# The convolution's token blocks beside the expert picks: 96 and 160 outputs in place of 128 and 128

## The chip, the cores and the metric

The kernel runs on one core of one Trainium2 chip. The metric is the device time of one execution in microseconds, lower is better. Each time given is a median over several runs; the traces come from one profiled execution.

## What is computed

The reference runs 256 tokens of width 1024 through two blocks and then through two layers of another kind (a gated feed-forward, a mixer, a second feed-forward each). Only the first two blocks matter here. Block one is attention and then an expert layer (PEER); block two is a convolution module and then an expert layer:

```python
a = h @ w_pw1 + b_pw1
a = a[..., :d] * sigmoid(a[..., d:])
a = conv31(a, w_dw, depthwise, padding 15) + b_dw     # 31 taps over the tokens
a = silu(layer_norm(a, g_ln, b_ln)) @ w_pw2 + b_pw2
h = h + g1 * a
# expert layer, 8 heads: the 16 best of 128 x 128 experts for every token and head
w = softmax(best 16 scores) * gelu(u[expert] . hb)
h = h + g2 * sum(w * v[expert])
```

Everything is float32. An output token of the convolution reads the 15 inputs to each side of it. The expert layers read, for each token, 128 rows of u and 128 rows of v from tables in HBM.

## The kernel before

The two expert layers run as one long phase, `gather`, with the whole convolution module between them put beside the picks. A pick is one gather: GpSimd fetches, for a wave of 32 tokens and 4 heads (128 partitions), one expert's u and v rows, 128 rows of 8 KB, 1.05 MB (L915). It goes into a ring of 10 pairs, 6 in `arena` and 4 in `held`; a pair is free again when TensorE has used its v. VectorE forms the dot product with u (L2515), ScalarE the gelu and a diagonal of 32 weights (L1191, L1197), TensorE adds weight times v to the sum of the wave in PSUM, two picks at a time (L1867). A wave is 32 picks, a layer 8 waves of 32 tokens, both layers 512 picks. A group is 16 picks; there are 32.

What each engine does between two picks is written out by hand in `gather_order`. A beat is a pick; for each of TensorE, ScalarE and VectorE a table lists the steps that follow the pick of a beat. Each engine works through its own list in order, and steps wait for each other through semaphores. For each group c there are steps at fixed beats: `scores` (TensorE and a copy of ScalarE), three parts of `choose` on VectorE, the last of which releases the gathers of the group, and `exps` on ScalarE (a softmax, for which an activation table is loaded and then the gelu's again). For each wave there are `rows` (its tokens turned) and `fold` (its sum added to `h_res`).

The convolution runs in two blocks of tokens, `GLU_COLS` for its inputs and `OUT_COLS` for its outputs. Each block b starts at the beat `CONV_BEATS[b]`, the beat at which the last fold that its inputs need is done, and goes through this chain, all in beats from that start:

- start to +3: squares, sum, normed input (`conv_squares`, `conv_sum`, `conv_shift`).
- +4 on: `pw1`, one chunk of 128 channels every 2 beats, two weight tiles each. From +7: `diags` and `taps`, four taps of a chunk in a beat, as products of TensorE with diagonals that ScalarE writes, for chunks 3 to 7 (until +48). From +13 to +43: `direct`, the same 31 taps of chunks 0 to 2 on VectorE, three instructions a beat (L2587).
- +48 to +53: `mean`, `var`, `var_root`, `spread`. Then `pw2`, one weight tile a beat for 8 beats, and `next_squares`, `next_sum`, `next_shift` (+64 to +67).
- +68 on: the queries of the second expert layer for the tokens of the block, 16 weight tiles, one every `QUERY_STEP[b]` beats.

`LATE_GROUPS` moves the scores and choose steps of a group to later beats: `LATE_GROUPS = {16: 8}` puts the scores of group 16, the first of the second layer, 8 beats later and its choose parts 4 beats later. SyncE loads the weight tiles (512 KB each) in the order in which TensorE uses them into 4 slots of `weights`. Products go to PSUM banks: taps have their own, scores and folds too, and the rest share three.

The parts of the order that the change touches:

```python
    for b, base in enumerate(CONV_BEATS):
        put("conv_squares", b, act=base)
        ...
            put("pw1", b, c, pe=glu + GLU_STEP * i, act=glu + GLU_STEP * i + 2, dve=glu + GLU_STEP * i + 3)
        ...
            beat = last + 20 + QUERY_STEP[b] * m
            put("query", 1, b, m, pe=beat, act=beat + 1)
```

Of the kernel before, what the change touches and what calls it, by code (L numbers as in the profile page):

```python
# [19 lines left out]
P = 128  # L20
D = 1024
KC = D // P
T = 256
# [7 lines left out]
TAPS = 31  # L31
# [27 lines left out]
GROUPS = WAVES * WAVE_GROUPS  # L59
WAVE_PICKS = WAVE_GROUPS * TOPK  # L60
PICKS = GROUPS * TOPK
GLU_COLS = [slice(0, 160), slice(160, 256)]
OUT_COLS = [slice(0, 128), slice(128, 256)]
WIDEST = 160
PW1_ORDER = [3, 0, 1, 2, 4, 5, 6, 7]
TAPPED = [3, 4, 5, 6, 7]
# [2 lines left out]
DIRECT_PART = 1  # L69
TAP_DIAGS = 8  # L70
GLU_SET = "gelu"
CONV_BEATS = (162, 258)
GLU_STEP = 2
DIRECT_BEATS = 31
QUERY_STEP = (1, 2)
LATE_GROUPS = {16: 8}
ARENA_PAIRS = 6
PAIR_RING = ARENA_PAIRS + 4
DIAGS = 8
# [7 lines left out]
ALL_GROUPS = LAYERS * GROUPS  # L87
QUERY_COLS = [[slice(0, 128), slice(128, 256)], OUT_COLS]
HELD_DONE = max(k for k in range(ALL_PICKS) if k % PAIR_RING >= ARENA_PAIRS) + 1
# [115 lines left out]
def gather_order():  # L205
# [3 lines left out]
    def put(what, *which, **beats):  # L209
        for engine, beat in beats.items():  # L210
            order[engine].setdefault(beat, []).append((what, *which))
# [21 lines left out]

    for b, base in enumerate(CONV_BEATS):
        put("conv_squares", b, act=base)
# [27 lines left out]
        for m in range(2 * H):  # L263
            beat = last + 20 + QUERY_STEP[b] * m
            put("query", 1, b, m, pe=beat, act=beat + 1)
    put("new_keys", 0, act=222)
    for c in range(2, ALL_GROUPS):
        beat = TOPK * (c - 1)
        late = LATE_GROUPS.get(c, 0)
        put("scores", c, pe=beat - 6 + late, act=beat - 4 + late)  # L270
# [183 lines left out]
def bass_two_blocks(nc, stream, mod_rows_in, c_rows, x_cols, ctx_cols, cols_in, const_in, tab_attn, tab_mix, rpb_windows, keys_in, gain_rows,  # L454
# [5 lines left out]
    with ExitStack() as ctx:  # L460
# [40 lines left out]
        def bank(pr):  # L501
            return ps[:, pr.bank, :]
# [4 lines left out]
        def col(name, k=0, n=1, rows=slice(0, P)):  # L507
            return cols[rows, COL[name][0] + k:COL[name][0] + k + n]
# [5 lines left out]
        def carve(sizes):  # L514
            at, got = 0, {}
            for name, n in sizes:
# [32 lines left out]
                  for name in ("ctx", "pt") for e in range(2)]  # L549
# [3 lines left out]
                   ("bv", TOPK), ("bp", TOPK), ("ab", 4 * TOPK), ("eq", 2 * TOPK * TOPK), ("res", 2 * TOPK), ("inv", 1),  # L553
                   ("idx", PICKS), ("gate", PICKS), ("raw", PICKS), ("act", PICKS), ("fold", 2 * HALF // 4),
                   ("diag", DIAGS * WAVE), ("y", HALF), ("uv", ARENA_PAIRS * 2 * D),
                   ("pad", KC * (T + TAPS - 1)), ("acc", KC * P), ("sqr", KC * WIDEST), ("sg", 2 * WIDEST),
                   ("tmp", 2 * P), ("taps", TAP_DIAGS * P)])
        sub_keys = R["keys"].rearrange("p (m n) -> p m n", m=2 * H)
        h_rows = R["hb"].rearrange("p (b n) -> p b n", b=2)
        pq = R["q"].rearrange("p (m t) -> p m t", m=2 * H)  # L560
# [37 lines left out]
        acc = R["acc"].rearrange("p (c t) -> p c t", c=KC)  # L598
# [162 lines left out]
        def wait_product(eng, pr, i=0, back=0):  # L761
            sems = tile_done if pr.on_tile else bank_ready
            eng.wait_ge(sems[pr.unit], pr.ready_per * i + (pr.ready - back * pr.ready_per))

        def wait_taken(eng, pr, i=0):
            eng.wait_ge(bank_taken[pr.bank], pr.use + pr.per * i)
# [17 lines left out]
        def landed(k):  # L784
# [8 lines left out]
        norm_cols = {"lat": slice(0, T), "ctx": slice(0, T), "first": QUERY_COLS[0][0], "late": QUERY_COLS[0][1],  # L793
                     "conv0": GLU_COLS[0], "next0": OUT_COLS[0], "conv1": GLU_COLS[1], "next1": OUT_COLS[1]}
        SQUARED = {"first": 0, "late": KC}
# [4 lines left out]
        def width(cols_of):  # L800
            return cols_of.stop - cols_of.start
# [126 lines left out]
        def _(act):  # L928
# [255 lines left out]
            def gather():  # L1184
# [65 lines left out]
                def conv_squares(b):  # L1250
                    for v in range(GLU_COLS[b].start // WAVE, GLU_COLS[b].stop // WAVE):
                        wait_taken(act, pl["fold", v])
                    square_block(f"conv{b}")
# [8 lines left out]
                def pw1(b, c):  # L1262
# [3 lines left out]
                    if n >= 2:  # L1266
                        act.wait_ge(gated_ready, n - 1)
                    cols_of = GLU_COLS[b]
                    t = sig[:, n % 2, 0:width(cols_of)]
# [18 lines left out]
                def tap_out(b, c):  # L1288
                    pr = pl["taps", b, c]
                    n = width(OUT_COLS[b])  # L1290
                    wait_product(act, pr)
                    taken(act.activation(acc[:, c, 0:n], bank(pr)[:, 0:n], ACT.Identity, bias=col("b_dw", c)), pr)

                def var(b):
                    n = width(OUT_COLS[b])
                    act.wait_ge(centred, 3 * b + 1)
                    act.activation(squares[:, :, 0:n], acc[:, :, 0:n], ACT.Square).then_inc(centred, 1)

                def var_root(b):
                    act.preload_act_table_set(ROOT_SET)  # L1300
                    inverse_root(pl["var", b], rstd[:, 0, OUT_COLS[b]], D)

                def spread(b):
                    act.wait_ge(centred, 3 * b + 3)
                    for c in range(KC):
                        act.activation(a_in[:, c, OUT_COLS[b]], acc[:, c, 0:width(OUT_COLS[b])], ACT.Silu,
                                       scale=col("g_ln", c), bias=col("b_ln", c)).then_inc(conv_act, 1)
# [243 lines left out]
        def _(pe):  # L1551
            def claim(pr, i=0):

                if pr.use > 1:
                    pe.wait_ge(bank_taken[pr.bank], pr.use - 1 + pr.per * i)
# [298 lines left out]
            def gather():  # L1854
# [80 lines left out]
                def pw1(b, c):  # L1935
                    pr = pl["pw1", b, c]
                    size = width(GLU_COLS[b])
                    claim(pr)
                    for e, t in enumerate(pl["t", "pw1", b, c]):
                        linear(t, bank(pr)[:, size * e:size * (e + 1)], lambda k: a_in[:, k, GLU_COLS[b]],  # L1940
                               chunks=FEEDS[f"conv{b}"] if e == 0 and c == PW1_ORDER[0] else None) \
# [247 lines left out]
        def _(dve):  # L2189
# [252 lines left out]
            def gather():  # L2442
# [118 lines left out]
                def pw1(b, c):  # L2561
                    n = KC * b + PW1_ORDER.index(c)
                    pr = pl["pw1", b, c]
                    size = width(GLU_COLS[b])
                    first = TAPS // 2 + GLU_COLS[b].start
# [576 lines left out]
```

## Time and profile before

| | |
|---|---|
| median of 3 runs | 2914.74 us (2914.03 to 2917.93) |
| the profiled execution | 2914.78 us, its span 2913.0 us |
| TensorE busy | 2210.0 us (76%) |
| VectorE busy | 1982.0 us (68%) |
| ScalarE busy | 1251.5 us (43%) |
| GpSimd busy | 662.3 us (23%) |
| DMA | 855.82 MB, mean 294 GB/s over the span |
| first and last pick's dot product | 355.4 and 1795.5 us |

Shares of the whole span say little here, since the stages have different limits. The profile's row of 40 slices (72.8 us each) and its windows are to be read beside each other: DMA share is the mean busy share of the 16 DMA engines and GB/s what they moved. In the rows of instructions a line like L1867 is a line of the kernel, "x16" the number of records, and the square brackets say how long the engine had been idle before and who released it. A matrix product in float32 leaves two records, so a tile of eight products has 16. PE is TensorE, DVE VectorE, ACT ScalarE, POOL GpSimd.

### The profile page before, as it was taken

To read this page: it belongs to the slowest core of one execution; us is meant where nothing else is said; L and a number is where in the kernel's file an instruction comes from. 1 tells how busy PE (TensorE), PEld (TensorE's weight loads), DVE (VectorE), ACT (ScalarE), POOL (GpSimd) and SP (SyncE) were. 2 spreads that over 40 slices of the span, in tenths; PEclk is the share of its full clock that TensorE was granted. 3 is DMA by queue.
4 is the path that set the end of the run, shared out by engine and by line. 5 is a ranking of instruction groups with operands and counts; after the bars stand their busy time and mean duration, and the time that the engine had idled before them with its cause. 6 is when DMAs were issued, how large, how long until landed. Compare 5 with 4: busy or idle time off the path is not lost. (4 is left out here: it accounts for less than half of the span.)

```text
span 2913.0 us, 39578 instructions
## 1 busy us (share of the span) xinstructions
PE 2210.0 (76%) x12890; PEld 1500.9 (52%) x12890; DVE 1982.0 (68%) x4304; ACT 1251.5 (43%) x3036; POOL 662.3 (23%) x600
## 2 busy tenths in 40 slices
PE   7988855544487577766444445999999999999998
PEld 3533733311174455544210112888758878885787
DVE  1886276677669556965776775777657777775677
ACT  3245232222357434653223333445444454464544
POOL 0420134444434333334444442000000000000000
PEclk9998977755598887888656555999999999999999
DMA  9970699999999999999999997665336656652564
GB/s 309 393 274 1 234 418 419 420 420 420 421 417 395 394 408 418 409 396 407 420 421 420 420 420 298 194 188 162 114 96 188 187 160 187 189 153 66 159 188 150
DMA packets 159304, 855.82 MB, mean 294 GB/s; under 512 B 17712, under 2 KB 17840, under 8 KB 92720
## 3 DMA queue, kind: packets, MB, share of 16 engines
q0 software_dynamic: 85392, 579.38, 48.5%
q1 hardware_dynamic: 72000, 261.73, 28.1%
q10 hardware_dynamic: 1760, 12.75, 1.3%
q8 instruction: 88, 1.44, 0.2%
q14 instruction: 64, 0.52, 0.0%
HBM read 852.73 MB, written 1.05 MB: 293 GB/s over the span
## 5 line engine op out<-in xcount | busy, mean ns | idle before, releaser
L915 POOL DMA_INDIRECT arena<-experts,arena x308 | 368.3, 1196 | 646.1 <-PE ps L1867 439.8
L1816 PE MATMUL ps<-a_both,w_hi 128*128 128x512 f32 x1408 | 503.0, 400 | 6.3 <-DVEq L2281 3.2
L1867 PE MATMUL ps<-arena 128*32 128x512 f32 x1232 | 236.9, 854 | 345.1 <-ACT arena L1197 337.6
L2515 DVE SCALAR_TENSOR_TENSOR arena<-arena 128x1024 f32<-128x1024 f32 x308 | 372.5, 1225 | 181.0 <-DMA arena<-experts,arena 171.6
L993 ACT ACTIVATE w_hi<-weights 128x512 fp32r<-128x512 f32 x528 | 333.4, 633 | 362.3 <-PE ps L1818 268.4
L2262 DVE TENSOR_TENSOR w_lo<-weights,w_hi 128x512 fp32r<-128x512 f32 x528 | 356.6, 690 | 164.7 <-ACT w_hi L993 153.0
L1818 PE MATMUL ps<-a_both,w_lo 128*128 128x256 f32 x1408 | 395.7, 281 | 0.0
L1191 ACT ACTIVATE arena<-arena 128x1 f32<-128x1 f32 x512 | 101.8, 199 | 616.3 <-DVE arena L2515 364.8
L2515 DVE SCALAR_TENSOR_TENSOR held<-held,arena 128x1024 f32<-128x1024 f32 x204 | 247.1, 1223 | 114.7 <-DMA held<-experts,arena 108.6
L1867 PE MATMUL ps<-held,arena 128*32 128x512 f32 x816 | 159.6, 867 | 212.2 <-ACT arena L1197 208.4
L915 POOL DMA_INDIRECT held<-experts,arena x204 | 237.5, 1164 | 334.2 <-PE ps L1867 298.0
L1816 PEld LDWEIGHTS ps<-a_both,w_hi 128*128 128x128 f32 x1408 | 265.2, 188 | 73.4 <-DVEq L2281 3.5
L1572 PEld LDWEIGHTS ps<-sq,weights 128*128 128x128 f32 x1792 | 243.8, 215 | 104.4 <-issue 88.4
L1572 PE MATMUL ps<-sq,weights 128*128 128x128 f32 (+2 forms) x1792 | 259.2, 307 | 35.3 <-DMA weights<-stream 28.8
L1867 PEld LDWEIGHTS ps<-arena 128*32 128x32 f32 x1232 | 33.6, 127 | 457.2 <-ACT arena L1197 421.6
L1818 PEld LDWEIGHTS ps<-a_both,w_lo 128*128 128x128 f32 x1408 | 266.6, 189 | 3.1
L1098 ACT ACTIVATE arena<-ps 128x512 f32<-128x512 f32 (+4 forms) x248 | 102.5, 422 | 236.8 <-PE ps L1572 130.5
L1197 ACT ACTIVATE arena<-gated,arena 128x32 f32<-128x32 f32 x512 | 165.4, 323 | 65.3 <-DVE gated L2504 17.3
L1867 PEld LDWEIGHTS ps<-held,arena 128*32 128x32 f32 x816 | 22.3, 128 | 284.1 <-ACT arena L1197 251.1
L1828 PE MATMUL ps<-w_hi,v_hi 128*128 128x512 f32 x352 | 139.7, 397 | 7.7 <-DVE v_lo L2668 7.7
L1828 PE MATMUL ps<-w_hi,v_lo 128*128 128x512 f32 x352 | 139.2, 396 | 0.0
L1828 PE MATMUL ps<-w_lo,v_hi 128*128 128x512 f32 x352 | 138.3, 393 | 0.0
(275 smaller groups left out, 3651.9 us busy)
## 6 DMA issues: line engine op xcount, KB each, us to landing
weights<-stream SPq DMA_DIRECT2D x497, 512.0 KB
arena<-mod_rows_in POOLq DMA_DIRECT2D x69, 512.0 KB, 9.0
mod_rows<-mod_rows_in POOLq DMA_DIRECT2D x11, 512.0 KB, 9.2
arena<-experts,arena POOLq DMA_INDIRECT x308
held<-experts,arena POOLq DMA_INDIRECT x204
arena<-gain_rows ACTq DMA_DIRECT2D x1, 3072.0 KB, 10.6
arena<-rpb_windows ACTq DMA_DIRECT2D x4, 512.0 KB, 15.6
arena<-keys_in ACTq DMA_DIRECT2D x2, 1024.0 KB, 9.4
```

The lines of the kernel that those rows point to most:

```text
L915: pool.indirect_dma_start(out=pair_of(k), out_offset=None, in_=experts[k // PICKS], in_offset=bass.IndirectOffsetOnAxis(ap=expert[:, at:at ...
L993: act.activation(w_hi[:, o % 2, part], weights[:, t.unit, part], ACT.Copy).then_inc(hi_ready, 1)
L1098: taken(act.activation(dst, src, ACT.Copy), pr)
L1191: act.activation(act_out[:, one], act_raw[:, one], ACT.Gelu).then_inc(gelu_done, 1)
L1197: act.activation(diag[:, k % DIAGS, :], gated_token(k), ACT.Copy, scale=act_out[:, one]) \
L1572: ins = pe.matmul(dst, wt(t, k, a, b), rhs(k), start=(k == 0), stop=(k == KC - 1))
L1816: pe.matmul(dst, w_hi[:, o % 2, cut], a_both[:, :, k, :], start=(k == 0), stop=False, skip_group_check=True)
L1818: ins = pe.matmul(dst[:, 0:T], w_lo[:, o % 2, cut], a_hi[:, k, :], start=False, stop=(k == KC - 1), skip_group_check=True)
L1828: ins = pe.matmul(ps[:, 2 * tb + half, :], v[:, b, at], w[:, o % 2, cut], start=(start and n == 0), stop=False, skip_group_check=True)
L1867: ins = pe.matmul(ps[first:first + WAVE, v % 2, :], diag[:, one % DIAGS, :], v_of(one, HALF * half, HALF * (half + 1)), start=(k % WAVE_PI ...
L2262: dve.tensor_tensor(w_lo[:, o % 2, part], weights[:, t.unit, part], w_hi[:, o % 2, part].bitcast(F32), ALU.subtract) \
L2515: dve.scalar_tensor_tensor(out=u, in0=u, scalar=1.0, in1=h_rows[:, v % 2, :], op0=ALU.mult, op1=ALU.mult, accum_out=act_raw[:, at:at + 1]) ...
```

## The change

The inputs of the two convolution blocks become 128 and 128 tokens (they were 160 and 96), the outputs 96 and 160 (they were 128 and 128). The first block needs only four waves for its inputs, so it starts at beat 130 in place of 162. The second block's queries come one a beat in place of one every two. Group 22, the first whose tokens now lie in the second block, gets its scores and choose steps later, as group 16 has them. Three buffers grow to the width of 160.

```diff
-GLU_COLS = [slice(0, 160), slice(160, 256)]
-OUT_COLS = [slice(0, 128), slice(128, 256)]
+GLU_COLS = [slice(0, 128), slice(128, 256)]
+OUT_COLS = [slice(0, 96), slice(96, 256)]
 WIDEST = 160
...
-CONV_BEATS = (162, 258)
+CONV_BEATS = (130, 258)
 GLU_STEP = 2
 DIRECT_BEATS = 31
-QUERY_STEP = (1, 2)
-LATE_GROUPS = {16: 8}
+QUERY_STEP = (1, 1)
+LATE_GROUPS = {16: 8, 22: 8}
...
-                   ("pad", KC * (T + TAPS - 1)), ("acc", KC * P), ("sqr", KC * WIDEST), ("sg", 2 * WIDEST),
-                   ("tmp", 2 * P), ("taps", TAP_DIAGS * P)])
+                   ("pad", KC * (T + TAPS - 1)), ("acc", KC * WIDEST), ("sqr", KC * WIDEST), ("sg", 2 * WIDEST),
+                   ("tmp", 2 * WIDEST), ("taps", TAP_DIAGS * P)])
```

## Rows read from the trace of the kernel before

**Rows 1.** The page's 40 slices of 72.8 us: DMA share in tenths, GB/s.
```profile
DMA  9970699999999999999999997665336656652564
GB/s 309 393 274 1 234 418 419 420 420 420 421 417 395 394 408 418 409 396 407 420 421 420 420 420 298 194 188 162 114 96 188 187 160 187 189 153 66 159 188 150
```
**Rows 2.** Windows: length, busy us (records) of five engines, TensorE clock, DMA share, GB/s.
```profile
355.00:800.00 445.00, 218.78 (x1576) 106.84 (x1576) 296.71 (x734) 134.93 (x420) 194.15 (x164) 0.67 1.01 420
...
1040.00:1095.00 55.00, 36.33 (x340) 24.56 (x339) 26.05 (x64) 15.58 (x56) 17.25 (x17) 0.91 1.02 417
...
1400.00:1780.00 380.00, 162.94 (x1032) 46.56 (x1032) 263.05 (x625) 110.87 (x349) 178.88 (x148) 0.56 1.01 420
```
**Rows 3.** Line 2515, the picks' dot products: ns min/median/max, first and last start.
```profile
L2515 DVE SCALAR_TENSOR_TENSOR arena<-arena x308: 1161/1226/1278, 355.4 to 1795.5; 128x1024 f32<-128x1024 f32 x154
```
**Rows 4.** Windows in which the DMA engines moved under 400 GB/s.
```profile
885.00:890.00 5.00, 4.91 (x30) 3.75 (x30) 4.29 (x11) 3.26 (x12) 3.24 (x3) 0.77 0.80 295
925.00:940.00 15.00, 13.15 (x94) 8.25 (x94) 14.61 (x35) 11.35 (x42) 8.02 (x6) 0.78 0.91 341
965.00:990.00 25.00, 17.66 (x128) 12.08 (x128) 10.74 (x22) 15.23 (x37) 10.20 (x9) 0.80 0.93 343
1020.00:1035.00 15.00, 13.14 (x83) 10.74 (x79) 11.95 (x22) 7.20 (x20) 8.41 (x5) 0.76 0.98 373
...
1230.00:1240.00 10.00, 9.37 (x81) 6.88 (x78) 10.00 (x25) 7.92 (x28) 6.03 (x5) 0.90 0.92 338
1270.00:1290.00 20.00, 17.00 (x128) 11.97 (x128) 6.34 (x13) 11.41 (x31) 6.07 (x6) 0.75 0.91 339
1320.00:1335.00 15.00, 13.27 (x112) 10.06 (x112) 11.62 (x21) 8.46 (x26) 9.96 (x7) 0.86 0.95 364
```
**Rows 5.** Timeline 1224 to 1231 us: start, us, engine, line, records, idle before.
```profile
1224.73 1.28 ACT L1221 ACT_TABLE_LOAD   x1
...
1226.26 1.28 ACT L1191 ACT_TABLE_LOAD   x1
...
1228.43 1.81 PE L1867 MATMUL ps<-arena 128*32 128x512 f32 x8 [3.43 <-ACT arena L1197]
...
1230.99 0.99 POOL L915 DMA_INDIRECT arena<-experts,arena  x1 [7.25 <-PE ps L1867]
```
**Rows 6.** Timeline of TensorE at full clock: pw1 tiles, taps, picks, a query tile.
```profile
838.76 4.53 PE L1572 MATMUL ps<-sq,weights 128*128 128x160 f32 x32
843.13 1.05 PE L1953 MATMUL ps<-arena 128*128 128x128 f32 x8
844.12 1.07 PE L1867 MATMUL ps<-arena 128*32 128x512 f32 x8
...
1141.67 3.71 PE L1572 MATMUL ps<-sq,weights 128*128 128x96 f32 x32
...
1335.95 2.05 PE L1572 MATMUL ps<-sq,weights 128*128 128x128 f32 x16
```
**Rows 7.** Timeline of TensorE after gaps: sums (L1578) and taps (L1953).
```profile
958.15 3.78 PE L1578 MATMUL ps<-arena,con 128*128 128x128 f32 x16 [6.31 <-ACT arena L1297]
...
1109.23 3.73 PE L1578 MATMUL ps<-arena,con 128*128 128x96 f32 x16
...
1221.21 3.78 PE L1953 MATMUL ps<-arena 128*128 128x128 f32 x16
...
1230.17 2.92 PE L1953 MATMUL ps<-arena 128*128 128x128 f32 x16
```
**Rows 8.** Groups of VectorE, 805 to 1335 us, by shape: busy us, mean ns, idle before.
```profile
L2447 DVE TENSOR_TENSOR sq<-h_res,rstd 128x1024 f32<-128x1024 f32 x2 | 2.5, 1226 | 5.2 <-ACT rstd L979 5.2
...
L2447 DVE TENSOR_TENSOR sq<-h_res,rstd 128x1280 f32<-128x1280 f32 x1 | 1.5, 1491 | 2.4 <-ACT rstd L979 2.4
```
**Rows 9.** Groups of ScalarE, 815 to 880 and 1115 to 1180 us, the input's shift.
```profile
L1232 ACT ACTIVATE sq<-sq,mod,gain 128x160 f32<-128x160 f32 x8 | 3.4, 505 | 0.0
...
L1232 ACT ACTIVATE sq<-sq,mod,gain 128x96 f32<-128x96 f32 x8 | 3.0, 451 | 0.0
```
**Rows 10.** Timeline of VectorE: the first step of the choice for group 16.
```profile
1071.98 0.49 DVE L2454 MAX8 arena<-arena 128x8 f32<-128x128 f32 x2 [14.29 <-issue]
```

## The prediction, made before the changed kernel ran

> **What bounds the kernel now.** The page comes first. Its row of GB/s stands at about 420 from the fifth slice to the twenty-third, with a few slices a little lower [rows 1]. The windows say it more sharply: from 355 to 800 us and from 1400 to 1780 us the DMA engines are at share 1.01 and move 420 GB/s, with VectorE busy for 67 and 69 per cent and TensorE for 49 and 43 [rows 2]. The picks run in that stretch, 512 gathers of 1.05 MB. Their first and last dot products stand at 355.4 and 1795.5 us [rows 3]. So the gather phase, 1440 of 2913 us, is a stream of bytes at 420 GB/s, and an engine's speed counts only where the stream runs dry. The change moves no byte (the same 120 weight tiles, the same picks), so it can only change the dry time.
>
> The reader is then to look for the dry time. Seven windows show under 400 GB/s [rows 4]. Dry time is length times (1 - GB/s / 420). In block 0: 5 x 0.298 = 1.5 us (885 to 890, call it A, behind the last pw1 tile), 15 x 0.188 = 2.8 us (925 to 940, B, the end of taps and direct taps), 25 x 0.183 = 4.6 us (965 to 990, C, mean to the first pw2), 15 x 0.112 = 1.7 us (1020 to 1035, D, the next norm to the first queries); together 10.6. In block 1: no A, then B 10 x 0.195 = 2.0, C 20 x 0.193 = 3.9, D 15 x 0.133 = 2.0; together 7.8. All of it is 18.4 us, 0.63 per cent of the time, and that is the most that any change of this kind could win.
>
> What makes it dry is a chain, shown here for B of block 1 and alike in the others: GpSimd issues no gather for 7.25 us because it waits for TensorE's pick product to free a pair of the ring; TensorE has waited 3.43 us for ScalarE's diagonal, and ScalarE had just loaded an activation table (1.28 us) for the softmax, with another behind it to go back [rows 5]. That all ten pairs and four weight slots are full by then I infer; nothing is left to move.
>
> **The change, part by part.** *Position.* Block 0's base goes from beat 162 to 130, 32 beats earlier, which is just one wave. Its choose, fold and rows steps repeat every 16 or 32 beats, so each conv step meets the same steps as before: direct taps at 143 to 173 (were 175 to 205), the last tap at 178 (210), next norm at 194 to 197, queries at 198 to 213 (230 to 245). Position alone I cost at nothing. The bound either way is the difference that two equal stages in two places show: C is 4.6 and 3.9, D 1.7 and 2.0 in blocks of the same 128 outputs, so 0.7 us either way.
>
> *Block widths in A.* In two beats of the pw1 stage TensorE does 2 tiles, 8 taps and two picks. A pair of tiles (32 records) takes 4.53 us at 160 columns and 3.71 at 96, one tile (16) 2.05 at 128; four taps (8 records, one beat's) take 1.05, a pair of picks 1.07. The records' ends reach over the next one's start (838.76 + 4.53 against 843.13: 0.16 us), which I take off a pair and half of it off the short ones: 4.37, 3.55, 1.98 a tile of 128 (3.96 a pair), 1.98 for the eight taps, 0.99 for the picks [rows 6]. The stream needs 2 x 1.05 MB + 2 x 0.52 MB = 3.15 MB / 420 = 7.5 us in that time. Block 0 before: 4.37 + 1.98 + 0.99 = 7.3 us, and A is 1.5. Block 1 before: 3.55 + 1.98 + 0.99 = 6.5 us, and A is 0. After: block 0 has 3.96 + 1.78 (taps of 96 at the pair's rate) + 0.99 = 6.7, block 1 has 3.96 + 2.19 (taps of 160) + 0.99 = 7.1. Between the two cases read, A becomes 0.4 and 1.1 us, as much as before. Net 0, ends -1.5 and +1.5.
>
> *Block widths in B.* VectorE is busy for 14.61 of 15 and 10.00 of 10 us there [rows 4]. An element costs it (1491 - 1226) / 256 = 1.04 ns [rows 8], so 32 columns on the three direct taps of a beat are 0.10 us. Of the 31 beats with direct taps (start +13 to +43) 9 lie in the pw1 stage (to +21), where the stream has the pace; in the other 22 VectorE sets it: 2.2 us off block 0, 2.2 us on to block 1. On block 1 comes TensorE at its lower clock (below): two groups of eight taps, 0.6 us each, half of it beside VectorE's work. B goes from 2.8 to 0.8 (it can't fall below nothing, so I credit 2.0) and from 2.0 to 4.8. Net +0.8, ends -1 and +3.
>
> *Block widths in C and D.* These are chains across engines with nothing beside them: the whole difference in length shows. VectorE: mean, spread and the normed product are 8 x n wide, 256 elements, 0.27 us each. ScalarE: a column costs (505 - 451) / 64 = 0.84 ns [rows 9]; a square of 256 more elements is 0.21 us, eight silu or shift instructions 8 x 32 x 0.84 ns = 0.21. TensorE: a sum or a tile of eight products costs 0.20 us per 32 columns at full clock. At half clock it is another matter. After TensorE has waited some us, the same 16 records of 128 columns take 3.78 us for 2.05 [rows 6, 7]: it runs at the lower of its two levels, 1.2 GHz for 2.4. There a sum over 96 columns took 3.73 us and one over 128 took 3.78 [rows 7]. So 96 wins nothing at that clock, and what limits both is not the columns. For 160 no row is all at the low clock. The bounds are nothing (as from 96 to 128) and columns in proportion, 3.78 x 32 / 128 = 0.95 us; at full clock the step from 128 to 160 is 4.37 / 2 - 1.98 = 0.21 us and twice that 0.42. I take 0.6, between the last two.
> Block 0 (96): C falls by 2 x 0.27 + 0.21 + 0.21 + 0.2 (the mean's sum, at full clock) = 1.15 us, D by 0.27 + 0.21 + 0.21 = 0.7. Block 1 (160): C grows by 1.15 + 0.6 (the variance sum) + 0.6 (the first pw2 tile) = 2.35, D by 0.7 + 2 x 0.6 = 1.9. Net +2.4 us, ends 0 (all symmetric) and +4.
>
> The Trainium skill has a rule on this. "TensorE: Matmul & The Clock Gate", section "Wait - 56ns, not 53.3ns?", gives the start-to-start time of matmuls as columns over 1.2 GHz when cold. By that rule 96 columns would be a quarter shorter at the low clock too, block 0 would win what block 1 loses, and the net of C and D would be 0. The two sums above disagree with it (3.73 against 3.78 us), and the forecast goes by them.
>
> *QUERY_STEP and LATE_GROUPS.* Block 1's 16 queries go at one a beat (326 to 341, were 326 to 356) and group 22 now needs block 1's queries, so its scores go from beat 330 to 338 and its choice to 341, 343 and 345. Block 0 did just this before: queries one a beat from 230, scores of group 16 at 242, choice from 245. VectorE then waited 14.29 us for those scores [rows 10], and the stream stayed at 417 GB/s from 1040 to 1095 us [rows 2], because the tiles fill it. A pair of beats needs 7.5 us of stream against 2 x 2.19 + 0.99 = 5.4 us of TensorE at 160 columns. Cost 0. If the cover went (the choice late for pick 352) it would cost at most those 14 us less the ten pairs in flight; the group index is ready 7 beats ahead of its first gather in both cases.
>
> **Sum.** 0 + 0.8 + 2.4 + 0 = +3.2 us. The profiled execution took 2914.78 us (span 2913.0) and the median is 2914.74, so no correction: 2914.8 + 3.2 = 2918.0 us. A measurement of this kernel can tell about 0.2 per cent, 5.8 us, from no change; the forecast lies inside that, on the slow side.
>
> **Rivals.**
> *It cancels.* Every width is symmetric and the two blocks exchange their losses: 2914.8. For it: the totals of columns are the same, and full-clock tiles are linear (1.78, 1.98, 2.19). Against it: the low-clock sums. 0.2.
> *Block 0 stops running dry, block 1 doesn't grow.* A and B of block 0 go (4.3 us) and C and D shrink by 1.85: 2908.7, 0.21 per cent faster. For it: block 0 has the larger loss, and VectorE's 22 beats are the reason for B. Against: the same 2.2 us come back in block 1, whose VectorE is as full (10.00 of 10 us, [rows 4]). 0.15.
> *Slower: TensorE stays at the low clock in block 1's taps.* Where: from the gap at about 1219 us until the last tap. Two beats there take 8 taps of 160 (3.78 + 0.6 = 4.4 us) and picks at 1.81 us [rows 5], 6.2 us against 2 x 1.05 MB / 420 = 5.0 us of stream. It decides as soon as TensorE's work at the low clock is longer than the stream's. Before, with 5.6 against 5.0, the next group but one was back at 2.92 us, part of it at the full clock [rows 7]. If it were not for five further pairs of beats: 5 x 1.2 = 6.0 us on top of 3.2, 2924.0. Against: a longer group keeps TensorE busier, and the clock came back while it was busy. 0.17.
> *The expert list of group 22 is late.* Priced above from its ceiling of 14 us; half of it, on the forecast's 3.2: about 2925. Against it stands the twin at group 16. 0.05.
>
> **How the numbers follow.** Forecast 0.43, the rivals 0.20, 0.15, 0.17 and 0.05. The forecast's own range is 2914 to 2922. The 8-in-10 range reaches down to the second rival and up past the third, with +3 on B and +4 on C and D together: 2909 to 2927. Faster by over 0.2 per cent (under 2909): 0.15 + 0.03 = 0.18. Slower (over 2920.6): 0.17 + 0.05 + 0.10 of the forecast's own = 0.32. Within: 0.50.
>
> **What would show it.** In the profile after, block 0's gaps come some 80 us earlier (32 beats of 2.5 us) and add up to 5.6 us (A 0.4, B 0.8, C 3.4, D 1.0), those of block 1 to 16.0 (A 1.1, B 4.8, C 6.2, D 3.9); each within a microsecond or so would bear the step out. TensorE's variance sum at 160 columns and low clock near 4.4 us confirms the step, 3.8 refutes it, and so does one of 96 below 3.3. VectorE's three direct taps are 0.10 us shorter and longer. The forecast is wrong if a dry window stands somewhere new (around block 1's queries, beats 326 to 345, or behind block 0's, beats 198 to 215), or if picks wait for GpSimd's expert list.

## The result, and the profile after

The changed kernel is slower: 2921.23 us median of 12 runs (2914.24 to 2931.55) against 2912.26 us of the kernel before, 12 runs beside it (2905.42 to 2919.81). The ratio is 1.0029, 95% interval 1.0018 to 1.0040, or 8.4 us (5.2 to 11.7). The forecast was 2918.0 us in a range of 2909 to 2927: the time is in the range, but the loss is nearly three times the forecast's 3.2 us, and it lies in the case "slower by over 0.2 per cent" and not in the likeliest one, "within".

The profiled execution of the changed kernel took 2918.03 us (span 2916.2), that of before 2914.78 (2913.0). These two differ by just 3.2 us, since the one of before is 2.5 us over its median and the one after 3.2 under its own. A stage read from one profile is therefore read again below in other kernels that share it.

The page of the changed kernel, its row of slices (72.9 us each), against [rows 1]:

```profile
GB/s 309 392 274 1 236 418 420 419 420 420 417 407 384 414 421 417 405 379 402 420 421 420 420 420 298 199 187 163 115 95 188 186 159 187 189 153 66 159 188 150
```

The first block's dip came one slice earlier, as the base did (407 384 414, where 395 394 408 stood one later), and the second block's is deeper: 379 where it was 396. Elsewhere in the gather phase it is about 420 as before. The windows of the changed kernel, against [rows 2, 4] (length, busy us and records of five engines, clock, DMA share, GB/s):

```profile
845.00:855.00 10.00, 9.37 (x69) 6.64 (x69) 8.43 (x22) 6.99 (x25) 5.58 (x4) 0.77 0.91 339
885.00:905.00 20.00, 15.79 (x117) 12.09 (x118) 5.38 (x13) 11.01 (x30) 6.89 (x7) 0.74 0.96 356
935.00:955.00 20.00, 16.96 (x129) 11.76 (x122) 13.39 (x24) 9.29 (x29) 8.48 (x7) 0.83 0.90 340
1230.00:1240.00 10.00, 9.47 (x73) 7.07 (x72) 10.00 (x25) 7.88 (x29) 7.16 (x5) 0.91 0.92 338
1265.00:1290.00 25.00, 18.06 (x166) 12.41 (x165) 10.56 (x17) 16.43 (x35) 7.13 (x7) 0.78 0.82 300
1325.00:1335.00 10.00, 8.72 (x57) 7.48 (x60) 10.00 (x17) 5.18 (x14) 6.17 (x4) 0.88 0.85 306
1400.00:1780.00 380.00, 160.49 (x1024) 45.02 (x1024) 268.99 (x646) 111.64 (x351) 185.27 (x153) 0.56 1.01 420
```

No dry window stands behind pw1 of block 0 (A). B of block 1 is what it was, 10 us at 338 to the digit; B of block 0 is 10 us at 339 (1.9 us, for 2.8). D of block 0, 935 to 955, has 20 x (1 - 340/420) = 3.8 us where 1.7 was read before. And C of block 1, 1265 to 1290, runs at 300 GB/s: 7.1 us, where it was 3.9.

What fills C of block 1 is seen in the timelines (start, us, instruction, idle before and releaser). TensorE in the changed kernel:

```profile
1250.52 2.42 PE L1578 MATMUL ps<-arena,con 128*128 128x160 f32 x16 [0.68 <-ACT arena L1292]
...
1260.72 4.63 PE L1578 MATMUL ps<-arena,con 128*128 128x160 f32 x16 [6.78 <-ACT arena L1297]
...
1277.28 4.64 PE L1572 MATMUL ps<-sq,weights 128*128 128x160 f32 x16 [2.59 <-ACT sq L1306]
...
1283.42 4.61 PE L1572 MATMUL ps<-sq,weights 128*128 128x160 f32 x32
```

GpSimd's gathers in the same stretch of it:

```profile
1254.21 0.94 POOL L915 DMA_INDIRECT held<-experts,arena  x1 [2.92 <-PE ps L1867]
...
1268.70 0.95 POOL L915 DMA_INDIRECT held<-experts,arena  x1 [12.29 <-PE ps L1867]
...
1283.77 1.11 POOL L915 DMA_INDIRECT arena<-experts,arena  x1 [6.14 <-PE ps L1867]
...
1295.28 1.70 POOL L915 DMA_INDIRECT held<-experts,arena  x1 [3.03 <-PE ps L1867]
```

TensorE in the kernel before, at the same steps (the mean's sum took 2.02 us there):

```profile
1259.88 3.40 PE L1578 MATMUL ps<-arena,con 128*128 128x128 f32 x16 [6.31 <-ACT arena L1297]
...
1274.94 3.78 PE L1572 MATMUL ps<-sq,weights 128*128 128x128 f32 x16 [2.36 <-ACT sq L1306]
...
1280.19 3.84 PE L1572 MATMUL ps<-sq,weights 128*128 128x128 f32 x32
```

And GpSimd before:

```profile
1253.84 0.95 POOL L915 DMA_INDIRECT held<-experts,arena  x1 [2.36 <-PE ps L1867]
...
1266.29 0.95 POOL L915 DMA_INDIRECT held<-experts,arena  x1 [10.25 <-PE ps L1867]
...
1290.50 1.64 POOL L915 DMA_INDIRECT held<-experts,arena  x1 [2.31 <-PE ps L1867]
```

From the gather ahead of the variance sum to the fifth pair behind it GpSimd needs 1295.28 - 1254.21 = 41.07 us, and needed 1290.50 - 1253.84 = 36.66: 4.4 us more. Of these, 2.04 lie ahead of the gather at 1268.70 (14.49 against 12.45), and the rest where the pw2 tiles stand, each pair of which is 0.77 us longer (4.61 against 3.84). A pair later the two kernels have drawn together again: 46.61 us for the sixth against 44.34, 2.3 more.

A later gather is not yet dry time. What the stream felt shows in two windows of 20 us that begin at about that gather. In the kernel before:

```profile
1254.00:1274.00 20.00, 8.08 (x96) 5.35 (x96) 14.74 (x33) 13.52 (x25) 5.34 (x5) 0.72 1.01 416
1274.00:1294.00 20.00, 17.31 (x136) 13.60 (x136) 7.92 (x16) 8.44 (x27) 8.00 (x8) 0.85 0.92 341
```

In the changed kernel:

```profile
1254.00:1274.00 20.00, 8.94 (x96) 6.64 (x96) 15.49 (x34) 11.66 (x20) 4.81 (x4) 0.80 0.89 355
1274.00:1294.00 20.00, 17.41 (x120) 13.84 (x120) 6.24 (x12) 9.32 (x26) 6.16 (x6) 0.77 0.89 334
```

The first window holds 0.2 us of dry time before and 3.1 in the changed kernel, the second 3.8 and 4.1. So nearly all of what C of block 1 grew by in this pair of profiles lies ahead of the first pw2 tile (1277.28 us), and the wider pw2 tiles behind it left the stream dry for hardly any longer.

### The profile page after: what moved, and what is told of

The parts are those of the page before. It is cut to its first block and busy times, and to the rows that moved or that the text cites. A ratio compares the mean times of both kernels' runs of the same rounds, so it can differ in the third digit from the quotient of the medians.

```text
span 2916.2 us, 39530 instructions
## 1 busy us (share of the span) xinstructions
PE 2222.4 (76%) x12890; PEld 1511.7 (52%) x12890; DVE 1981.6 (68%) x4304; ACT 1250.8 (43%) x3036; POOL 665.3 (23%) x600
## 5 line engine op out<-in xcount | busy, mean ns | idle before, releaser
L1098 ACT ACTIVATE arena<-ps 128x512 f32<-128x512 f32 (+6 forms) x248 | 102.6, 423 | 271.9 <-PE ps L1572 152.9
```

Source lines behind the costliest of these rows:

```text
L1098: taken(act.activation(dst, src, ACT.Copy), pr)
```

## The experiments

The tables use one measure: dry time, length x (1 - GB/s / 420), over windows of 2.5 us (those at 408 GB/s and more taken as full), given to a stage by the beat in which a window starts: from the block's start, A is beats 20 to 33, B to 49, C to 63, D to 79.

| kernel | ratio to before, 95% | A0 | B0 | C0 | D0 | A1 | B1 | C1 | D1 |
|---|---|---|---|---|---|---|---|---|---|
| before | 1 | 1.6 | 2.9 | 4.5 | 1.7 | 0 | 2.0 | 4.0 | 2.0 |
| e1_queries | 0.9999 (0.9988, 1.0010) | 1.9 | 1.3 | 3.2 | 0 | 0.4 | 2.0 | 3.3 | 1.7 |
| e9_keys_later | 1.0014 (1.0002, 1.0026) | 1.5 | 1.9 | 3.0 | 2.3 | 0 | 1.3 | 3.5 | 2.6 |
| e2_outputs | 1.0023 (1.0012, 1.0035) | 1.0 | 2.9 | 2.4 | 1.7 | 0.1 | 2.7 | 8.4 | 4.4 |
| e3_inputs | 1.0044 (1.0029, 1.0058) | 1.7 | 3.6 | 3.6 | 1.1 | 0.6 | 3.4 | 8.0 | 3.0 |
| changed | 1.0029 (1.0018, 1.0040) | 0.3 | 1.9 | 3.3 | 3.8 | 0.3 | 2.2 | 7.1 | 2.8 |
| e4_after_again | 1.0032 (1.0019, 1.0046) | 0.4 | 2.1 | 3.6 | 3.6 | 0.2 | 2.1 | 7.9 | 2.7 |
| e5_pw2_128 | 1.0031 (1.0019, 1.0042) | 0.1 | 3.5 | 3.6 | 2.1 | 0.2 | 2.6 | 8.0 | 4.2 |
| e6_direct_128 | 1.0036 (1.0023, 1.0049) | 0.6 | 3.5 | 3.5 | 3.0 | 0.7 | 4.4 | 7.9 | 2.1 |
| e10_seam_128 | 1.0019 (1.0008, 1.0029) | 0.2 | 1.5 | 3.0 | 3.9 | 0.1 | 2.3 | 4.2 | 3.3 |
| e12_both_gaps | 1.0021 (1.0012, 1.0030) | 2.9 | 5.2 | 2.4 | 4.0 | 0.1 | 2.1 | 4.6 | 1.7 |
| e7_warm_after | 0.9998 (0.9988, 1.0007) | 0.3 | 3.6 | 0.4 | 0.7 | 0.1 | 2.7 | 3.4 | 2.2 |
| e8_warm_before | 0.9979 (0.9970, 0.9988) | 2.1 | 2.4 | 0.6 | 1.9 | 0 | 0.6 | 1.1 | 0 |
| e11_warm_more | 0.9981 (0.9972, 0.9990) | 1.4 | 2.3 | 1.0 | 0 | 0 | 1.8 | 1.0 | 0 |

How far one cell can be trusted shows between e10 and e12. They are the same kernel up to D of block 0, yet their A0 and B0 are 1.7 us together in one and 8.1 in the other. A cell of one kernel tells nothing of a microsecond or two; a column that holds over all kernels of one kind does.

### The parts of the change, one after another

e1 takes the queries' step and the late group alone:

```diff
-QUERY_STEP = (1, 2)
-LATE_GROUPS = {16: 8}
+QUERY_STEP = (1, 1)
+LATE_GROUPS = {16: 8, 22: 8}
```

> The kernel before with QUERY_STEP = (1, 1) and LATE_GROUPS = {16: 8, 22: 8} alone, all widths and beats as before. Widths theory (the step from 128 to 160 outputs in block 1 costs, in the chains where nothing hides it): ratio to the kernel before 1.000, within 0.0007, since TensorE needs 5.1 us for a pair of beats and the stream 7.5. Rival (the denser queries or the late choice of group 22 cost): 1.001 or more, with a new dry window of 1 us or more between beats 326 and 350.

Measured: 0.9999 (0.9988 to 1.0010), 2912.29 us. Those two lines cost nothing.

e2 adds the outputs and their buffers to e1, with the inputs and the base as before:

```diff
-OUT_COLS = [slice(0, 128), slice(128, 256)]
+OUT_COLS = [slice(0, 96), slice(96, 256)]
```

> As e1, and OUT_COLS 96 and 160 with the three buffers wider; inputs 160 and 96 and the first base at beat 162 stay. Widths theory: this step alone carries the loss: ratio to the kernel before 1.0015 to 1.003, dry time in block 1's C and D 3 us above before, block 0's 1.5 us below. Rival (clock phase or position carries it): no more than 1.0007 here.

Measured: 1.0023 (1.0012 to 1.0035), 2919.79 us. The step from e1 is 0.0024, 7 of the 8.4 us: the loss is in the outputs' widths.

e3 adds the inputs to e2, with block 0 still at beat 162; only the base, 130, is then missing:

```diff
-GLU_COLS = [slice(0, 160), slice(160, 256)]
+GLU_COLS = [slice(0, 128), slice(128, 256)]
```

> As e2, and GLU_COLS 128 and 128; the first base still at beat 162. Widths theory: as e2 within 0.0005, block 0's A falls from 1.5 us to about 0.4 and block 1's rises from 0 to about 1. Rival: the pw1 stage of block 1 (7.1 us of TensorE in 7.5 of stream) pushes VectorE's direct taps of 160 late: 0.001 above e2.

Measured: 1.0044 (1.0029 to 1.0058), 2923.84 us. That is above e2 by 0.0021, with intervals that overlap a little (e3 has six runs), and by the middles the base then gives back 0.0012 to 0.0015. Why e3 stands above e2 was not followed up. A of block 0 is 1.7 us here, with pw1 tiles of 128 columns, as it was with 160. It fell to 0.3 only when the block began at beat 130.

e4 is the changed kernel itself, run beside e1 to e3:

> The changed kernel once more, for another profile and another interval. It differs from e3 only in the first base, beat 130 in place of 162. Widths theory: 1.003, equal to e3 within 0.0005. Rival (position: where the clock's steps fall in the chains of block 0): e3 stands 0.001 or more below this run. In two profiles of this one kernel block 0's and block 1's dry time then differ by 1 us or more with the same instructions.

Measured: 1.0032 (1.0019 to 1.0046), 2920.92 us. The loss repeats, and with it C1 (7.9), D0 (3.6) and A0 (0.4).

### Which width in block 1

e5 is the changed kernel with pw2's products of block 1 at 128 of the 160 columns:

```diff
-                    linear(t, bank(pr)[:, 0:width(OUT_COLS[b])], lambda k: a_in[:, k, OUT_COLS[b]]) \
+                    n = min(P, width(OUT_COLS[b]))
+                    linear(t, bank(pr)[:, 0:n], lambda k: a_in[:, k, OUT_COLS[b].start:OUT_COLS[b].start + n]) \
```

> The changed kernel, but block 1's pw2 products take 128 of their 160 columns (the last 32 tokens' products are left out); everything else as changed. Chain theory (in C every column of every product stands on the path, the tiles behind the first pw2 tile too, which the prediction left out): the first tile 4.64 to 3.78 us, the next pairs 4.6 to 3.85 us, dry time of block 1's C from 7.1-7.9 to 5.5 or less, ratio to the kernel before near 1.002, 0.001 under the changed kernel. Rival (C's growth comes from VectorE, ScalarE and the variance sum alone): C stays within 0.5 us of 7.5 and the ratio at 1.003.

Measured: 1.0031 (1.0019 to 1.0042), 2920.33 us: no gain, C1 stays at 8.0. The theory fell, and its rival came true as it was worded: the growth of C comes from VectorE, ScalarE and the variance sum. The timeline of TensorE in e5:

```profile
1279.92 3.78 PE L1572 MATMUL ps<-sq,weights 128*128 128x128 f32 x16 [2.58 <-ACT sq L1306]
...
1297.75 2.63 PE L1572 MATMUL ps<-sq,weights 128*128 128x128 f32 x16 [2.27 <-DMA weights<-stream]
1301.52 3.75 PE L1572 MATMUL ps<-sq,weights 128*128 128x128 f32 x16 [1.13 <-DMA weights<-stream]
```

The first tile took 3.78 us and not 4.64, as it should, and GpSimd reached the fifth pair after 38.9 us, where the changed kernel needed 41.07. The stream moved no more for it. The two windows of 20 us from the gather ahead of the variance sum, in e5:

```profile
1257.00:1277.00 20.00, 9.11 (x96) 6.49 (x96) 15.14 (x34) 12.01 (x21) 4.84 (x4) 0.78 0.88 354
1277.00:1297.00 20.00, 15.90 (x124) 11.73 (x120) 7.80 (x15) 9.85 (x28) 7.23 (x7) 0.79 0.89 320
```

That is 3.1 and 4.8 us of dry time, for 3.1 and 4.1 in the changed kernel. What TensorE saved became waits for weights, 2.27 and 1.13 us (the kernel before has such waits there too, of 0.92, 1.72 and 0.74 us), and the tile at 1301.52 ran at the low clock again. The width of the pw2 tiles is not shown to cost anything.

e6 is the changed kernel with VectorE's direct taps of block 1 at 128 of the 160 columns:

```diff
-                            x = padded[:, c, out_cols.start + j:out_cols.stop + j]
-                            to = acc[:, c, 0:width(out_cols)]
+                            n = min(P, width(out_cols))
+                            x = padded[:, c, out_cols.start + j:out_cols.start + n + j]
+                            to = acc[:, c, 0:n]
```

> The changed kernel, but VectorE's direct taps of block 1 take 128 of their 160 columns (32 columns of three chunks are left out). The prediction's step for B: VectorE sets the pace of 22 beats, so 2.2 us less, dry time in B of block 1 from 2.1 to nothing, ratio 0.0008 under the changed kernel. Rival (VectorE runs ahead and the ring waits for ScalarE and TensorE): B stays at 2 us, within 0.3, and the ratio is that of the changed kernel.

Measured: 1.0036 (1.0023 to 1.0049), 2920.39 us. B1 did not fall (4.4; 2.2 and 2.1 in the changed kernel), nor the time. VectorE's width isn't what sets B, full as VectorE is there. (e6 has six runs.)

e10 is the changed kernel with all of block 1's chain from mean to pw2 at 128 of 160 columns, on TensorE, ScalarE and VectorE, of which this is the core:

```diff
                 def mean(b):
...
-                    n = width(OUT_COLS[b])
+                    n = min(P, width(OUT_COLS[b]))
                     sum_squares(pl["mean", b], lambda k: acc[:, k, 0:n], KC)
```

> The changed kernel, but in block 1 the chain from mean to pw2 (the sums for mean and variance, the spread and the pw2 products) takes 128 of the 160 columns; 32 tokens of that block are left out there. Theory (the width of these products, at 4.6 us in place of 3.8 for 16 records at the low clock, is what lengthens stage C of block 1): C1's dry time falls from 7.1 to 7.9 us to about 4 us, the time falls by 3.5 to 4 us, the ratio to before from 1.003 to 1.002 or below. Rival (C1 is set by something else, as with the narrower pw2 alone): C1 stays above 7 us and the ratio at 1.003.

Measured: 1.0019 (1.0008 to 1.0029), 2918.83 us. C1 is back at 4.2. Its gathers (its later lines stand one further down):

```profile
1253.70 0.95 POOL L915 DMA_INDIRECT held<-experts,arena  x1 [2.51 <-PE ps L1868]
...
1266.20 0.95 POOL L915 DMA_INDIRECT held<-experts,arena  x1 [10.29 <-PE ps L1868]
...
1290.43 1.64 POOL L915 DMA_INDIRECT held<-experts,arena  x1 [2.31 <-PE ps L1868]
```

36.73 us, where before had 36.66 and the changed kernel 41.07. One window from beat 49 to 63 of block 1 says it once more. In the kernel before:

```profile
1247.00:1298.00 51.00, 34.10 (x301) 24.46 (x299) 27.69 (x59) 24.81 (x62) 17.02 (x16) 0.83 0.97 388
```

In the changed kernel:

```profile
1247.00:1301.00 54.00, 39.31 (x302) 29.25 (x301) 28.05 (x59) 25.26 (x61) 17.12 (x17) 0.84 0.92 365
```

In e10:

```profile
1245.00:1298.00 53.00, 35.88 (x314) 26.23 (x310) 27.83 (x60) 25.92 (x66) 18.10 (x16) 0.84 0.96 387
```

All six kernels with sums of 160 columns and no fillers have 7.1 to 8.4 us in C1, all five with 128 and no fillers in that stage have 3.3 to 4.6. So the width of the chain is the cause in C of block 1, some 4 us. In the time it is 0.0010 to 0.0013, or 3 to 4 us, by the middles of intervals that overlap.

Which part of the chain it is follows from e5 and e10 together: with pw2 alone at 128 C1 stays, with the sums, the square and the spread at 128 too it goes. The windows of 20 us from the gather ahead of the variance sum agree. The first holds 3.1 to 5.0 us of dry time in the five kernels that are 160 wide from the mean to pw2 (mean 3.8), 3.1 in e5, and 0.2 to 2.7 in the five with sums of 128 and no fillers (mean 1.2). The second holds 3.0 to 4.8 (mean 4.1), 4.8 in e5, and 1.9 to 3.8 (mean 2.8). So about two thirds of the growth lies ahead of pw2. The last third is not explained by the pw2 tiles, which e5 made narrow. No run narrowed the part ahead of pw2 alone.

### The low clock

e7 is the changed kernel with products that nothing uses, at the places where TensorE waits on other engines in C and D of both blocks:

```diff
+        put("warm", b, 0, 20, pe=last + 2)
+        put("warm", b, 1, 14, pe=last + 3)
+        put("warm", b, 2, 8, pe=last + 6)
+        put("warm", b, 3, 14, pe=last + 16)
+        put("warm", b, 4, 12, pe=last + 18)
...
+                def warm(b, place, n):
+                    for _ in range(n):
+                        pe.matmul(ps[:, TAP_BANK, 0:128], const("ident"), const("ones"), start=True, stop=True,
+                                  skip_group_check=True)
```

> The changed kernel with products of constants that nothing reads (20, 14, 8, 14 and 12 of 128 columns, into the taps' bank) put where TensorE waits in C and D of both blocks, so that its clock stays up. Clock theory: the variance sum of block 1 takes 2.4 us and not 4.6, picks 1.07 and not 1.94, the first pw2 tile 2.4; C and D of both blocks lose 6 us of dry time or more together, ratio to the kernel before 1.0005 or less. Rival (the low clock is beside the path, or the added products delay the picks): dry time within 1 us of the changed kernel's 22 to 24, ratio 1.003 or more.

Measured: 0.9998 (0.9988 to 1.0007), 2912.35 us; the changed kernel with them takes what the kernel before takes.

e8 is the kernel before with the same fillers:

> The kernel before with the same added products. Clock theory: 3 to 6 us less, ratio 0.998 to 0.999, and the difference between this and e7 is the part of the change's cost that is not the clock: 0.0015 or less. Rival: ratio 1.000, and the change costs 0.003 with and without the added products.

Measured: 0.9979 (0.9970 to 0.9988), 2905.16 us, better than both kernels. Its TensorE in C of block 1 (the fillers are L1993, and later lines stand 7 further down):

```profile
1250.94 4.73 PE L1993 MATMUL ps<-con 128*128 128x128 f32 x40
1257.32 2.05 PE L1585 MATMUL ps<-arena,con 128*128 128x128 f32 x16 [1.65 <-ACT arena L1304]
...
1271.03 2.05 PE L1579 MATMUL ps<-sq,weights 128*128 128x128 f32 x16 [1.25 <-ACT sq L1313]
```

The variance sum takes 2.05 us for 3.40 and the first pw2 tile 2.05 for 3.78: the engine is at its upper level, and the granted clock of the whole stage is 1.00 for 0.83, with 409 GB/s for 388:

```profile
1244.00:1292.00 48.00, 39.82 (x389) 31.47 (x387) 27.62 (x60) 24.85 (x64) 17.94 (x16) 1.00 1.01 409
```

In e7 the 160-column sum took 2.45 us where it took 4.63. The fillers save 0.0031 to 0.0034 in the changed kernel and 0.0021 in the one before. e7 against e8, 0.0019 (5.5 us), is what the change costs with the clock kept up, where it costs 8.4 us without. That would leave some 3 to 4 us for the low clock by the middles, but by the widths of the intervals this difference of differences is known only to about 0.0017, or 5 us, so it isn't shown. What is shown is that the fillers help either kernel: the dry time of C and D in both blocks together falls from 17.0 to 6.7 us in the changed kernel and from 12.2 to 3.6 in the one before. And the width counts without the low clock too: C1 is 3.4 in e7 and 1.1 in e8.

e11 adds fillers in B, where TensorE waits for diagonals, to e8:

```diff
+        for at in (34, 36):
+            put("warm", b, 5, 12, pe=base + at)
```

All its fillers go to columns 256 to 384 of the taps' bank, where e8's went to 0 to 128. Those in B run while the bank's taps are being summed, so e11 stands for its time alone.

> The kernel before with the filler products of e8_warm_before and two more groups of 12 in the stage at the end of the taps (the stage B of both blocks). Theory (the low clock lengthens that stage too): B's dry time falls below 2.4 and 0.6 us, and the ratio to before is below e8's 0.9979, near 0.9975. Rival (TensorE is behind with taps and picks there, so that fillers delay what ends the stage): B rises by 1 us or more and the ratio is 0.9979 or above.

Measured: 0.9981 (0.9972 to 0.9990), 2907.05 us. No better than e8. B0 stayed (2.3 for 2.4) and B1 rose by 1.2, as the rival said, which is within what one cell tells; the two ratios can't be told apart. The clock is not shown to matter in B.

### Stage D of block 0

D0 was 0 to 2.3 us in the five kernels without fillers that start block 0 at beat 162, and 2.1 to 3.9 in the five at 130. e9 asks whether the load of the second layer's keys, which was issued ahead of D0 at base 162 and behind it at 130, had kept the stream busy:

```diff
-    put("new_keys", 0, act=222)
+    put("new_keys", 0, act=236)
```

> The kernel before with one edit: ScalarE issues the load of block 0's new keys at beat 236 of block 0's schedule, where it was beat 222. Theory (the keys' megabyte was what kept the stream busy in stage D of block 0, between its next norm and its first queries): D0's dry time rises from 1.7 us by about 2 us, the ratio to before is about 1.0007 (+2 us). Rival (the cover was not the keys, and D0 in the changed kernel grew by the length of its chain alone): D0 stays between 0 and 1.7 us, ratio 1.0000.

Measured: 1.0014 (1.0002 to 1.0026), 2913.06 us, D0 2.3. The medians hardly differ (2912.57 us for the kernel before beside it), two of e9's eleven runs stand near 2924, and the profiled execution is e9's fastest (2909.61). The load went out here:

```profile
1039.12 0.33 ACTq L1226 DMA_DIRECT2D arena<-keys_in  x1
```

That is behind every dry window of D0 (1020 to 1035 us), as in the changed kernel, so the edit did what the theory needs. D0 rose by 0.6 us and not by 2, and reached 2.3 where the kernels at beat 130 have up to 3.9. One profile does not rule the keys out, but they are not shown to be the cause, and by this run they are not the whole of it.

e12 puts fillers into D0 of e10 alone:

```diff
+        if b == 0:
+            put("warm", b, 3, 14, pe=last + 16)
...
+            put("warm", b, 4, 12, pe=last + 18)
```

> The kernel of e10_seam_128 (the changed kernel with 128 of 160 columns from block 1's mean to pw2, 32 tokens left out there) and filler products in stage D of block 0 alone: 14 ahead of the next norm's sum, 12 ahead of the first query. Theory (the change's loss is two gaps: C of block 1 by its width, D of block 0 by the low clock of the queries behind it): D0's dry time falls from 3.9 us to about 0.7 as with all fillers, C1 stays at 4.2, the ratio to before falls from 1.0019 to about 1.0009. Rival (what D0 loses is made up elsewhere, and the rest of the change's loss lies outside these gaps): the ratio stays at 1.0019, with D0 lower and another stage higher, or with the dry time lower and the time the same.

Measured: 1.0021 (1.0012 to 1.0030), 2919.47 us; D0 4.0. The theory fell. TensorE in D0 of e12:

```profile
936.18 2.02 PE L1585 MATMUL ps<-arena,con 128*128 128x96 f32 x16
938.04 2.87 PE L1994 MATMUL ps<-con 128*128 128x128 f32 x24
941.94 1.07 PE L1874 MATMUL ps<-held,arena 128*32 128x512 f32 x8 [1.03 <-ACT arena L1203]
942.93 2.13 PE L1579 MATMUL ps<-sq,weights 128*128 128x96 f32 x16
949.30 1.94 PE L1874 MATMUL ps<-held,arena 128*32 128x512 f32 x8 [4.24 <-ACT arena L1203]
951.17 6.87 PE L1579 MATMUL ps<-sq,weights 128*128 128x96 f32 x32
```

and in D0 of the changed kernel:

```profile
927.17 3.73 PE L1578 MATMUL ps<-arena,con 128*128 128x96 f32 x16
934.63 1.94 PE L1867 MATMUL ps<-held,arena 128*32 128x512 f32 x8 [3.73 <-ACT arena L1197]
936.50 2.88 PE L1572 MATMUL ps<-sq,weights 128*128 128x96 f32 x16
942.00 1.94 PE L1867 MATMUL ps<-held,arena 128*32 128x512 f32 x8 [2.62 <-ACT arena L1197]
```

The sum was fast (2.02 for 3.73), the first query too, and the pair of picks behind it came not a bit earlier: 7.36 us after the pair ahead (941.94 to 949.30), and 7.37 in the changed kernel (934.63 to 942.00). It waits for ScalarE's diagonal. What TensorE saved became a longer wait (4.24 for 2.62 us), in which the clock fell, and the next two query tiles took 6.87 us. In e7 the same fillers stand in D, TensorE waits the same 4.24 us for the same pair (936.65 us), and yet D0 is 0.7. So the low D0 of e7 does not come from the fillers in D; whether it comes from those in C ahead of it was not tested.

So why D0 is longer at beat 130 stays open. It isn't the chain: in e2 GpSimd's gathers stand at the same distances (9.32 us from 1010.60 to 1019.92 there, 9.33 from 927.50 to 936.83 in the changed kernel), and D0 is 1.7. The difference is in what else was under way. In 20 us at the same place of the stage the queue of the weights moved 1.10 MB in e2 and 0.69 in the changed kernel, 1 us of stream at 420 GB/s. The queue in e2 (packets, MB, share):

```profile
q1 hardware_dynamic: 313, 1.10, 13.7%
```

And in the changed kernel:

```profile
q1 hardware_dynamic: 202, 0.69, 8.6%
```

That fits with keys that had pushed the weight tiles back, which is argued and not shown; e9 speaks against it as the whole cause.

## Why the prediction was right and wrong

The frame held. The gather phase is a stream, the change moved no byte, only dry time moved, and the size lay within what those gaps can hold. As means over the kernels that share the order (before, e1 and e9; changed and e4), the stages went by: A0 -1.3, B0 0, C0 -0.1, D0 +2.4, A1 +0.1, B1 +0.4, C1 +3.9, D1 +0.7; together +6.0 (before rounding) of the 8.4 us. The other 2.4 are not placed; the interval on the 8.4 is 3.2 wide to either side.

- *QUERY_STEP and LATE_GROUPS, 0:* right (e1: 0.9999).
- *Position, 0 (0.7 either way):* right as a net cost, wrong as a step. At beat 130 A0 is 1.3 us less (e12's 2.9 stands against that) and D0 2.4 more. That "each conv step meets the same steps as before" held for the picks and folds, but the keys' load and the state of the stream are not among those that repeat. Which of them matters stays open (e9, above).
- *Block widths in A, -1.1 and +1.1:* A0 came out as forecast (0.3 and 0.4 us for 0.4), for a reason that e3 refutes: at beat 162 the narrower tiles left A0 at 1.7. A1 stayed at 0.3 and 0.2 us for 1.1. The rule "between the two cases read" took the tile's width for the cause, from two blocks that differ in place too.
- *Block widths in B, -2.0 and +2.8:* the step failed. A VectorE that was busy for 10.00 of 10 us was taken for the bound [rows 4]. Its price was right: three direct taps take 0.97 us at 160 columns for 0.87 at 128. Its place in the chain was not. VectorE is as full in the changed kernel, with the same 338 GB/s and wider instructions, and narrower ones in e6 gave nothing back. [rows 5] had named another chain: GpSimd waits for a pick product, that for ScalarE's diagonal, and ScalarE had its table loads to do. In the kernel before the dot product of that pick was done at 1224.8 us and ScalarE took it up at 1227.55, behind the loads, so VectorE was ahead there. (One pair earlier, at 1222.92 us, ScalarE had waited 2.67 us for VectorE, which had steps of the choice to do, so VectorE has a part too, though not by the width of its taps.) No run took the table loads out: that they hold the stage is argued. In all B of block 1 rose by 0.4 us where 2.8 stood.
- *C and D of block 0, -1.15 and -0.7:* that 96 columns win nothing at the low clock was right (927.17: 3.73 us, as in [rows 7]). But the rest of the 1.15 isn't there in the mean (3.45 for 3.57) and D0 rose.
- *C of block 1, +2.35:* the direction and the mechanism were right for the part ahead of pw2, whose size was off. Between the mean's sum and the gather behind the variance sum the working had 0.27 (VectorE's step) + 0.21 (the square) + 0.6 (the variance sum) = 1.1 us. The gather came 2.04 us later: 0.47 ahead of the variance sum, just as forecast, 1.23 by the sum itself (4.63 against 3.40; wholly at the low clock it is 4.64 against 3.78, so 0.86 even there), and 0.34 behind it, a third of a microsecond that no term had. In dry time it was 2.9 (3.1 for 0.2 in the first 20 us). The mean's sum costs 0.40 (2.42 against 2.02), not 0.2. The other half of the 2.35, the spread and the first pw2 tile, was taken as fully exposed, "the whole difference in length shows". There it doesn't show as such: the first tile at 128 in e5 won nothing, and neither did the pairs behind it, 0.77 us shorter each. So a forecast of 2.35 against 3.9 was nearer than its terms: one half too small, the other put on a link whose width isn't shown to cost.
- *D of block 1, +1.9:* 2.8 and 2.7 us came, for a forecast of 3.9. By the mean of its kind it rose by 0.7.

The errors were of both signs: B was put at +0.8 and is +0.4, A and position at 0 and are -1.2 in A, D0 at -0.7 and is +2.4, C of both blocks at +1.2 and is +3.8, D1 at +1.9 and is +0.7. Two of them decide, C1 and D0. That the time lies within the forecast's range owes something to errors that cancel.

Of the rivals, *it cancels* fell with C1, *block 0 stops running dry* with B0, and *the expert list of group 22 is late* with e1. *The low clock in block 1's taps* (2924) gave nearly the right time by a mechanism that did not happen. After a group of taps at 4.12 us the picks were at full speed again four microseconds later:

```profile
1228.41 4.12 PE L1953 MATMUL ps<-arena 128*128 128x160 f32 x16
1232.46 1.07 PE L1867 MATMUL ps<-held,arena 128*32 128x512 f32 x8
```

In C, where the chain has no cover, the low clock does lengthen the variance sum (4.63 us for 2.45 in e7). How much of the change's own cost it is stays open: 5.5 us without it for 8.4 with it, a difference within the noise.

The rule that the Trainium skill gives ("TensorE: Matmul & The Clock Gate", section "Wait - 56ns, not 53.3ns?"), time in proportion to columns when cold, was set aside in the forecast for 96 columns, rightly. From 128 to 160 it holds nearly: 4.64 / 3.78 = 1.23, where the columns are as 1.25. For 160 the rule and not the row next to it would have given the better term (0.95 for 0.86, where 0.6 was taken).

## What to carry to other kernels

Where a stream of gathers fills the time and a chain across engines cuts it, an engine that is busy for all of a window is not thereby what holds the stream; follow the gather's own releaser. A link's added length is not by itself dry time: here the stream stayed at 416 GB/s while a pair of gathers came 12.45 us behind the pair ahead, lost 2.9 us more when it came 14.49 us behind, and is not shown to have lost anything by the longer tiles that followed. So test each link alone before its length goes into a sum. Splitting unevenly cost more on the wide side than the narrow side won (C: +3.9 and -0.1 us). At TensorE's low clock a narrower product wasn't faster and a wider one was slower, which may be part of it; with the clock kept up the wide side still lost more (C1 3.4 in e7 for 1.1 in e8, C0 0.4 for 0.6). Where such a chain leaves TensorE waiting, products that nothing uses can hold the clock up until the next link (0.2 per cent here, with fillers in C and D); where the next link waits for another engine anyway, they gave nothing (D of block 0 in e12).

## What was not expected of the hardware

At the low clock, 16 records took 3.73 us at 96 columns, 3.78 at 128 and 4.64 at 160: 0.233, 0.236 and 0.290 us each, a floor and then nearly a proportion. The weight loads beside them took 3.49, 3.49 and 4.24 us, so that the load may be that floor; that was not tested.

With 40, 28 and 16 records of filler (4.73, 3.39 and 2.05 us) in C of block 1 the granted clock was 1.00 throughout, over idle times of 1.65 and 1.25 us between them. In e12 an idle gap of 4.24 us let it fall within the very stage that had been filled.

Two executions of the same instructions up to beat 194 had 1.7 and 8.1 us of dry time in A and B of block 0. The executions themselves differed: e10's profiled one took 2912.01 us, 6.8 under its median, and e12's 2921.62, 2.2 over. A stage of one profile is worth no more than that, and only columns over several kernels carried the findings here.
